# First expert block prepared during routing, and router logits in column groups

## The chip, the cores and the metric

The kernel runs on one core of one Trainium2 chip. The metric is the device time of one execution in microseconds (us); the median of 3 runs of the kernel before is 3233.79 us (3230.36 to 3246.12).

## What is computed

Two layers of a backbone over 1024 latent tokens and 256 context tokens of width 1024. Each layer mixes tokens in three branches, merges them, multiplies by `w_o` and adds the result to `x`. Then comes the part that the change touches: a norm, a router and a mixture of 16 experts.

```python
s = jax.nn.sigmoid((h @ router_w).astype(jnp.float32))   # router_w is 1024 x 16
...
_, eidx = lax.top_k(jnp.where(emask, sb, -jnp.inf), TOP_K)
w = jnp.take_along_axis(s, eidx, axis=-1)
...
def expert_block(args):
    xblk, e = args
    return (jax.nn.silu(xblk @ w1[e]) * (xblk @ w3[e])) @ w2[e]
```

A token goes to 2 experts of its best group of 4. The tokens of an expert are padded to blocks of 128, each block goes through its expert (1024 to 512 to 1024), and the rows are added back by token. Layer 0 routes all 1280 tokens (10 tiles of 128), layer 1 only the 1024 latent ones (8 tiles).

## The kernel before, in words

A layer is a row of stages, each of them one block of five instruction streams with a barrier at its end. The two stages here are `mix_and_route` and `experts`. Arrays in SBUF are views of one arena (`place`, and `part` for fp32r). A product at near-fp32 accuracy is `split_product` (L218 to L220): both sides are split into a rounded part and a remainder, and three fp32r matmuls are summed.

**`mix_and_route`** goes over the token tiles. For tile t, TensorE computes `x @ w_o` in two halves of 512 columns (`product`, 24 matmuls each), VectorE adds it to `x` (`update`, L2201 and L2205) and norms it into `H2` (`norm`, L2218 and L2221), TensorE transposes `H2` (`turn`, L2030), ScalarE copies that to SBUF (`copy_turned`, L2113), and TensorE computes the router logits (`logits`, L2042: 8 matmuls with a 128x128 stationary tile and 16 moving columns). All streams are written out by hand in one loop over i, in which product i runs beside the logits of tile i - 2. For each pair p of tiles ScalarE takes the sigmoid (`score`, L2120), VectorE chooses two experts per token (`mark_groups` from L2230, `choose`, `weigh`), TensorE counts ranks within experts with a triangular matrix (`rank`, L2055 to L2057), VectorE turns ranks into slots (`locate`, ends with the write of `dest` at L2292), and GpSimd scatters token numbers and weights to `slot_info` in HBM (`send`, L2371, four indirect DMAs per pair). GpSimd also takes the remainder of each merged tile (`leave_merged`, L2365), from what ScalarE rounded (`round_merged`, L2108). At the end VectorE and TensorE make `plan`: the expert and the start of each block. Matmuls of the identity (`keep_turning`, L226) fill gaps of TensorE. The weights of the first expert (layer 0), or of the first one and a half (layer 1), are loaded near the end of the stage.

**`experts`** runs the blocks. ScalarE loads a block's token numbers from `slot_info` (`load_tokens`, L2615), GpSimd gathers its rows (`gather`, L2773), TensorE transposes them (`turn_slots`, L2523), ScalarE copies them raw and rounded (`copy_turned`, L2636), VectorE or GpSimd takes the remainder (`leave_turned`, L2763), and TensorE runs `up(0)` (w1), `up(1)` (w3), `turn_gated` (L2559) and `down` (L2571). VectorE splits each expert's weights in four pieces (`split_weights`: cast L2709, subtract L2711). SP loads the next expert's weights; those of expert 1 wait until the first two gathers have landed. In front of the loop stand, one after the other: the loads and gathers of blocks 0 and 1, their transposes and copies, the split of expert 0, and `up` for block 0:

```python
            keep_turning(s, pe, banks[4], 17 if last else 28)
            for n in range(2):
                turn_slots(0, n, n)
                turn_slots(1, n, n)
...
            pe.wait_ge(s_xfirst, 2)
...
            up(0, 0, first, slot)
            pe.wait_ge(s_3c, 1)
            up(1, 0, first, slot)
```

Of the kernel before, what the change touches and what calls it, by code (L numbers as in the profile page):

```python
# [212 lines left out]
RT_TOTAL = RT_ROW + 1  # L213
# [1651 lines left out]
def mix_and_route(s, layer, last):  # L1865
# [21 lines left out]
    rw = place(at, KD, EXP)  # L1887
    rt = place(at + KD * EXP, RT_TOTAL)
    ones = place(at + KD * EXP + RT_TOTAL, P)
    at += KD * EXP + RT_TOTAL + P  # L1890
    tri, thr, iota = rt[:, RT_TRI:RT_TRI + P], rt[:, RT_THR:RT_THR + NT], rt[:, RT_IOTA:RT_IOTA + EXP]
    desc, start = rt[:, RT_DESC:RT_DESC + EXP], rt[:, RT_START:RT_START + EXP]
    upto, row = rt[:, RT_UPTO:RT_UPTO + EXP], rt[:, RT_ROW:RT_ROW + 1]
    free = [at]
# [13 lines left out]
    nb, acc, nbr, cmp, cols, before = cell(8), cell(EXP), cell(EXP), cell(EXP), cell(8), cell(EXP)  # L1908
    info, infof = s["info"], s["info"][:].bitcast(F32)
# [13 lines left out]
    s_ms = sem("chosen_before")  # L1923
    s_pp, s_rk, s_dest = sem("ranks"), sem("ranks_read"), sem("slots_known")
# [5 lines left out]
    s_w0, s_w2 = sem("w13_loaded"), sem("w2_loaded")  # L1930

# [10 lines left out]
    with nc.Block() as block:  # L1942
        @block.sync
        def _(sp):
# [20 lines left out]
            for t in range(NQ):  # L1965
                if t == NQ - 1:
                    if last:
                        sp.wait_ge(s_mm, 2 * NQ)
                        sp.dma_start(w13[:, 1], s["a"]["w13"][layer, 0]).then_inc(s_w0, 16)
                        sp.dma_start(w2, s["a"]["w2"][layer, 0]).then_inc(s_w2, 16)  # L1970
                    else:
                        sp.wait_ge(s_lg, 8)
                        sp.dma_start(w13[:, 0, KD:], s["a"]["w13"][layer, 0, :, KD:]).then_inc(s_w0, 16)
# [3 lines left out]
                sp.wait_ge(s_h2, t + 1 if t < NQ - 1 else NQ + 1)  # L1977
                sp.dma_start(s["h2_rows"][t * P:(t + 1) * P], H2[t % 3]).then_inc(s_hst[t % 3], 16)
# [8 lines left out]
            sp.wait_ge(s_w0, 16)  # L1987
# [8 lines left out]
        def _(pe):  # L1996
# [10 lines left out]
            def product(t, h):  # L2007
# [5 lines left out]
                for k in range(KD):  # L2013
                    if t == 0:
                        pe.wait_ge(s_wlo, h * KD + k + 1)
                    mm = split_product(pe, banks[n % 4][:], (MHI[:, t, k, :], MLO[:, k, t * P:(t + 1) * P]),
                                       (whi[h][:, k, :], wlo[h][:, k, :]), k == 0, k == KD - 1)
                mm.then_inc(s_mm, 1)
# [15 lines left out]
            def logits(t):  # L2034
                if t == 0:
                    pe.wait_ge(s_ld, 64)
                elif t % 2 == 0:
# [22 lines left out]

            for n in range(2 * NW):
                broadcast(n)
# [913 lines left out]
```

## Time and profile before

| what | us |
|---|---|
| profiled execution, device time | 3237.38 |
| its span in the trace | 3235.6 |
| median of 3 runs | 3233.79 |
| PE busy | 3104.6 (96%) |
| DVE busy | 1685.7 (52%) |
| ACT busy | 895.3 (28%) |
| POOL busy | 847.9 (26%) |

PE is TensorE, PEld its weight loads, DVE is VectorE, ACT ScalarE, POOL GpSimd, SP the queue of SyncE. Busy time is an instruction's time on its engine; matmuls are pipelined, so their records overlap and the distance between two starts is the better measure. A fp32 matmul leaves two records. Times in the rows are us from the span's start, except where ns is said.

### The profile page before, as it was taken

Reading aid. Unit: us, or ns where it says so; the run is one execution under the profiler, and the core shown is the slowest. Engines: PE = TensorE matmul, PEld = TensorE weight load, DVE = VectorE, ACT = ScalarE, POOL = GpSimd, SP = SyncE. Lnnn points to the kernel's source line nnn. Section 1 sums busy time; section 2 is a strip of 40 time slices with the busy share of each in tenths; the row PEclk is TensorE's granted clock in tenths of the full one; section 3 lists DMA queues with packets and bytes.
Section 4 is the critical chain, followed back from the end, with each engine's and each line's share of the span. In section 5 each row is a group of like instructions: output and inputs, shape, how many; then the busy total and the mean of one; then the engine's idle time right before and its main releaser. Section 6 shows DMA issues by size and latency. Waiting matters only on the chain. (4 is left out here: it accounts for less than half of the span.)

```text
span 3235.6 us, 46744 instructions
## 1 busy us (share of the span) xinstructions
PE 3104.6 (96%) x16036; PEld 2408.4 (74%) x16037; DVE 1685.7 (52%) x2469; ACT 895.3 (28%) x1693; POOL 847.9 (26%) x536
## 2 busy tenths in 40 slices
PE   7999899999999989999999999899999999999998
PEld 5887787777777877766666888788777877666665
DVE  5473377777622576423554566266222256886640
ACT  4321364111112322222222332265211132222222
POOL 0150000110111225444344023000111122676664
PEclk9999999999999999999999999999999998999999
DMA  6122343444413247756687412242111234898853
GB/s 265 56 88 82 107 121 105 134 138 138 138 58 151 105 155 275 233 164 220 233 299 232 186 76 88 73 144 74 52 44 45 72 122 176 310 340 287 285 168 84
DMA packets 157386, 495.20 MB, mean 153 GB/s; under 512 B 30498, under 2 KB 81314, under 8 KB 134436
## 3 DMA queue, kind: packets, MB, share of 16 engines
q1 hardware_dynamic: 110880, 389.59, 32.7%
q0 software_dynamic: 17568, 59.82, 8.0%
q10 hardware_dynamic: 28804, 43.98, 4.4%
q8 instruction: 87, 1.43, 0.2%
q14 instruction: 47, 0.39, 0.0%
HBM read 417.27 MB, written 76.39 MB: 153 GB/s over the span
## 5 line engine op out<-in xcount | busy, mean ns | idle before, releaser
L218 PE MATMUL wide<-part,part 128*128 128x512 f32 (+2 forms) x2416 | 974.7, 403 | 28.2 <-DVE part L2711 14.7
L220 PE MATMUL wide<-part,part 128*128 128x512 f32 (+2 forms) x2416 | 929.9, 385 | 0.0
L219 PE MATMUL wide<-part,part 128*128 128x512 f32 (+2 forms) x2384 | 915.3, 384 | 0.0
L218 PEld LDWEIGHTS wide<-part,part 128*128 128x128 f32 x2416 | 458.7, 190 | 139.4 <-issue 48.1
L219 PEld LDWEIGHTS wide<-part,part 128*128 128x128 f32 x2384 | 452.9, 190 | 100.5 <-issue 18.4
L220 PEld LDWEIGHTS wide<-part,part 128*128 128x128 f32 x2416 | 457.7, 189 | 91.7
L2709 DVE CAST part<-place 128x2048 fp32r<-128x2048 f32 x128 | 188.5, 1473 | 378.4 <-DMA place<-in_w 371.1
L1851 POOL TENSOR_TENSOR place<-place,place 128x512 f32 (+3 forms) x80 | 105.5, 1318 | 1066.3 <-DVE place L1815 1066.3
L2571 PE MATMUL bank<-place,place 128*128 x832 | 367.6, 595 | 3.9 <-ACT place L2665 2.7
L2711 DVE TENSOR_TENSOR part<-place,part 128x2048 fp32r<-128x2048 f32 x128 | 357.7, 2795 | 4.4
L2571 PEld LDWEIGHTS bank<-place,place 128*128 128x128 f32 x832 | 154.6, 191 | 179.6 <-issue 179.6
L218 PE MATMUL bank<-part,part 128*128 128x512 f32 (+1 forms) x608 | 227.6, 374 | 0.0
L220 PE MATMUL bank<-part,part 128*128 128x512 f32 (+1 forms) x608 | 214.5, 353 | 0.0
L2763 POOL TENSOR_TENSOR part<-place,part 128x512 fp32r<-128x512 f32 x104 | 174.3, 1684 | 128.6 <-ACT part L2636 128.6
L219 PE MATMUL bank<-part,part 128*128 128x512 f32 (+1 forms) x576 | 202.0, 351 | 0.0
L1815 DVE TENSOR_TENSOR place<-wide,place 128x512 f32<-128x512 f32 (+1 forms) x80 | 55.1, 689 | 261.3 <-PE wide L1709 122.0
L1782 DVE SCALAR_TENSOR_TENSOR place<-place,silu,place 128x512 f32<-128x512 f32 x252 | 177.7, 772 | 13.1 <-DMA place<-in_ada_w 13.0
L1748 ACT ACTIVATE place<-wide 128x512 f32<-128x512 f32 x80 | 47.8, 598 | 477.2 <-PE wide L220 477.2
L2671 ACT ACTIVATE place<-bank,toadd 128x512 f32<-128x512 f32 x104 | 71.5, 688 | 268.2 <-PE bank L2571 260.5
L849 POOL TENSOR_TENSOR place<-place,place 128x512 f32<-128x512 f32 x34 | 51.4, 1512 | 337.6 <-DVE place L821 337.6
L1469 DVE CUSTOM_DVE_ANT_0 place<-wide,place 128x640 f32<-128x640 f32 (+1 forms) x144 | 111.6, 775 | 50.9 <-PE wide L1367 50.3
L218 PEld LDWEIGHTS bank<-part,part 128*128 128x128 f32 x608 | 114.8, 189 | 24.6 <-issue 9.2
(290 smaller groups left out, 4009.1 us busy)
## 6 DMA issues: line engine op xcount, KB each, us to landing
place<-in_w SPq DMA_DIRECT2D x118, 1024.0 KB, 11.9
place<-in_w SPq DMA_DIRECT2D x35, 2048.0 KB, 9.6
place<-in_ada_w ACTq DMA_DIRECT2D x72, 512.0 KB, 3.7
place<-in_w_gates SPq DMA_DIRECT2D x32, 640.0 KB, 4.3
place<-in_bias SPq DMA_DIRECT2D x96, 192.0 KB, 3.7
place<-in_ada_w SPq DMA_DIRECT2D x6, 2048.0 KB, 17.5
place<-in_w_rows SPq DMA_DIRECT2D x6, 2048.0 KB, 7.6
place<-in_w_gates SPq DMA_DIRECT2D x16, 768.0 KB, 4.5
```

What stands on the lines that cost most here:

```text
L218: pe.matmul(out, left[0], right[0], start=first, stop=False)
L219: pe.matmul(out, left[0], right[1], start=False, stop=False)
L220: return pe.matmul(out, left[1], right[0], start=False, stop=last)
L1469: dve.tensor_tensor_reduce(out=pr[n % 2][h][:, 0:w], in0=wide[h][:, 0:w], in1=to_add, scale=1.0, scalar=-3e38, op0=ALU.add, op1=ALU.max, a ...
L1782: dve.scalar_tensor_tensor(sums[:, w], pieces[p % 2][:, kk], col, sums[:, w], ALU.mult, ALU.add)\
L1815: dve.tensor_tensor(to, banks[2 * (n % 3) + 1][:, 0:tn], sg[m % 2][:, 0:tn], ALU.mult)\
L1851: pool.tensor_tensor(to, to, prod[c % 2][:, 0:tn], ALU.add).then_inc(s_mg, 1)
L2571: mm = pe.matmul(banks[6 + h][:], gt[:, k, :], w2[:, bass.ds(slot, 1), k, h * 512:(h + 1) * 512] .rearrange("p o n -> p (o n)"), start=k = ...
L2671: act.activation(yb[b][:, h * 512:(h + 1) * 512], banks[6 + h][:], ACT.Copy, scale=weight[b])\
L2709: dve.tensor_copy(whi[:, b, at], w13[:, b, at]).then_inc(s_whi, 1)
L2711: dve.tensor_tensor(wlo[:, b, at], w13[:, b, at], whi[:, b, at].bitcast(F32), ALU.subtract)\
L2763: pool.tensor_tensor(xlo[b][:, at], xraw[b][:, at], xhi[b][:, at].bitcast(F32), ALU.subtract)\
```

## The change

1. **Router logits in column groups.** The router weights are padded from 16 to 32 columns and become the stationary side; four matmuls at a time fill four groups of 32 rows of one PSUM area (`logit_parts`). ScalarE copies the area to SBUF (`copy_parts`), and one more matmul with a 0/1 matrix (`fold`) adds the groups. `logit_parts` of tile i - 2 stands in the middle of the first half of product i, the fold behind it.
2. **Block 0's tokens from ranks.** `locate` also keeps each token's rank within expert 0 plus 1 (`key`). VectorE compares it with 1 to 128 (`mark_slots`), TensorE sums token numbers over that (`list_tokens`), and VectorE writes `togather[0]`. GpSimd gathers block 0 from it in `mix_and_route`, ahead of the last pair's four scatters; TensorE, ScalarE and VectorE turn, copy and split the rows there too (`turn_first`, `copy_first`).
3. **Expert 0's weights are split in `mix_and_route`**, in quarters of 2048 columns: ScalarE rounds all four (`round_first`), GpSimd takes the remainder of two and VectorE of one (`leave_first`); the last quarter's remainder is left to VectorE at the start of `experts`. In layer 1 the load is halved, and the second half and `w2` come behind the store of the last `x` tile; the last tile's `h2` store moves from SP's queue to ScalarE's.
4. **`experts` starts with `up` of block 0.** Only block 1 is loaded and gathered at its start; its transposes stand in the middle of `up(1)` (`turn_second`). In layer 1 the broadcasts of `g2` stand between `up(0)` and `up(1)`. Of the filling matmuls, 8 + 12 + 6 + 7 + 28 (17 in layer 1) become 4 + 6 + 2.

On GpSimd's stream, at the end of `mix_and_route` and the start of `experts` in layer 0, this stood before (`part_10240_8816` is the remainder of the merged tiles, `place_1024_8823` and `_8824` are the rows of blocks 0 and 1):

```order
L2365 TENSOR_TENSOR part_10240_8816<-place_10240_6101,part_10240_49 128x8x128 x2
L2371 DMA slot_info<-info,dest 20608x2 x12
L1942 UNCONDITIONAL_BRANCH
L2754 UNCONDITIONAL_BRANCH
L2773 DMA place_1024_8823<-h_rows,togather 128x1024
L2773 DMA place_1024_8824<-h_rows,togather 128x1024
L2791 MEMSET place_1024_10676 128x1024
```

Now the same place reads so (`part_16384_8878` is the remainder of expert 0's weights):

```order
L2483 TENSOR_TENSOR part_10240_8816<-place_10240_6101,part_10240_49 128x8x128 x2
L2489 DMA slot_info<-info,dest 20608x2 x4
L2496 TENSOR_TENSOR part_16384_8878<-place_16384_8876,part_16384_8879 128x2048
L2489 DMA slot_info<-info,dest 20608x2 x4
L2496 TENSOR_TENSOR part_16384_8878<-place_16384_8876,part_16384_8879 128x2048
L2504 DMA place_1024_8823<-h_rows,togather 128x1024
L2489 DMA slot_info<-info,dest 20608x2 x4
L1966 UNCONDITIONAL_BRANCH
L2886 UNCONDITIONAL_BRANCH
L2905 DMA place_1024_8824<-h_rows,togather 128x1024
```

Two subtracts of 2048 columns and one gather stand between the last three groups of scatters, and one gather is left behind the barrier.

On ScalarE's stream, behind the last norm of layer 0, this stood before (`place_1024_8840` is the last transposed tile, `place_35_8844` the scores):

```order
L2143 ACTIVATE place_7_8865<-eps_col 128x1
L2113 ACTIVATE place_1024_8840<-bank 128x512 x2
L2120 ACTIVATE place_35_8844<-bank 128x32
L1942 UNCONDITIONAL_BRANCH
L2612 UNCONDITIONAL_BRANCH
```

Now it reads so (`place_133_8873` and `_8874` are the copied logit parts, `part_16384_8879` the rounded weights):

```order
L2211 ACTIVATE place_9_8865<-eps_col 128x1
L2182 ACTIVATE place_133_8873<-bank 128x128
L2231 ACTIVATE part_16384_8879<-place_16384_8876 128x2048
L2263 DMA h_rows<-place_1024_8826 128x1024
L2175 ACTIVATE place_1024_8840<-bank 128x512 x2
L2182 ACTIVATE place_133_8874<-bank 128x128
L2188 ACTIVATE place_37_8844<-bank 128x32
L2231 ACTIVATE part_16384_8879<-place_16384_8876 128x2048 x3
```

One quarter of the weights and the `h2` store stand ahead of the copies of the last transposed tile, three quarters behind the last scores.

The diff, cut to its core:

```diff
+            def logit_parts(t):
+                if t == 0:
+                    pe.wait_ge(s_ld, 64)
+                pe.wait_ge(s_tc, 2 * t + 2)
+                if t >= 2:
+                    pe.wait_ge(s_ptc, t - 1)
+                at = P + t % 2 * P
+                for h in range(KD // 4):
+                    for j in range(4):
+                        mm = pe.matmul(banks[6][32 * j:32 * j + 32, at:at + P], rw[:, 4 * h + j, :],
+                                       HT2[t][:, 4 * h + j, :], start=h == 0, stop=h == KD // 4 - 1)
+                mm.then_inc(s_pt, 1)
             def logits(t):
-                pe.wait_ge(s_tc, 2 * t + 2)
+                pe.wait_ge(s_ptc, t + 1)
                 at = t % 2 * EXP
-                for k in range(KD):
-                    mm = pe.matmul(banks[6][:, at:at + EXP], HT2[t][:, k, :], rw[:, k, :], start=k == 0,
-                                   stop=k == KD - 1)
-                mm.then_inc(s_lg, 1)
+                pe.matmul(banks[6][:, at:at + EXP], parts[t % 2], fold, start=True, stop=True).then_inc(s_lg, 1)
...
+            def list_tokens(t):
+                pe.wait_ge(s_oh, t + 1)
+                mm = pe.matmul(banks[5][:, 256:257], onehot[:, t], tokens[:, t:t + 1], start=t == 0, stop=t == NQ - 1)
...
+            def round_first(i):
+                act.wait_ge(s_mm, 2 * NQ)
+                act.wait_ge(s_t, 2 * NQ)
+                act.wait_ge(s_half0[i // 2], 16)
+                at = slice(i * QK, (i + 1) * QK)
+                act.activation(fhi[:, at], fraw[:, at], ACT.Copy).then_inc(s_fhi, 1)
...
+                if i >= 2:
+                    copy_parts(i - 2)
                 if i % 2 and i >= 3:
                     score(i // 2 - 1)
                 if i == NQ - 1:
                     norm_first_half()
+                if i == NQ:
+                    round_first(0)
+                    t = NQ - 1
+                    act.wait_ge(s_h2, NQ + 1)
+                    act.dma_start(s["h2_rows"][t * P:(t + 1) * P], H2[t % 3]).then_inc(s_hst[t % 3], 16)
...
+                do(dve.scalar_tensor_tensor(key[:, 2 * p:2 * p + 2], SB[:, :, 0], 1.0, M[p % 2][:, :, 0], ALU.add, ALU.mult))
...
+            def mark_slots(t):
+                dve.tensor_scalar(onehot[:, t], slots, key[:, t:t + 1], None, ALU.is_equal).then_inc(s_oh, 1)
...
+                if i == NQ:
+                    for t in range(NQ - 2):
+                        mark_slots(t)
...
+            dve.wait_ge(s_list, 1)
+            do(dve.tensor_scalar(wd[:, 0, 0:1], banks[5][:, 256:257], float(TOK), None, ALU.add))
+            dve.tensor_copy(togather[0][:, 0:1], wd[:, 0, 0:1]).then_inc(s_first, 1)
...
+            def leave_first(i):
+                pool.wait_ge(s_fhi, i + 1)
+                at = slice(i * QK, (i + 1) * QK)
+                pool.tensor_tensor(flo[:, at], fraw[:, at], fhi[:, at].bitcast(F32), ALU.subtract).then_inc(s_flo, 1)
+            def gather_first():
+                for q in range(3):
+                    pool.wait_ge(s_xst[q], 16 * len(range(q, NQ, 3)))
+                    pool.wait_ge(s_hst[q], 16 * len(range(q, NQ, 3)))
+                pool.wait_ge(s_first, 1)
+                pool.indirect_dma_start(out=xb, out_offset=None, in_=s["h2_rows"],
+                                        in_offset=bass.IndirectOffsetOnAxis(togather[0][:, 0:1], 0))\
+                    .then_inc(s_xb[0], 16)
...
+                if i == NQ:
+                    leave_first(0)
+                if i == NQ + 2:
+                    leave_first(1)
+                    gather_first()
                 if i % 2 == 0 and i >= 4:
                     send(i - 4)
                     send(i - 3)
...
+            pe.sem_inc(s_tx, 2)
+            up(0, 0, 0, slot_of(0))
             if last:
                 for h in range(2):
                     cols = [s["mod"][:, layer, 5 * KD + 4 * h + j, 0:1] for j in range(4)]
                     broadcast_columns(s, pe, cols, banks[6 + h]).then_inc(s_g2, 1)
+            up(1, 0, 0, slot_of(0), turn_second)
+            if last:
                 pe.wait_ge(s_g2c, 2)
-            keep_turning(s, pe, banks[4], 17 if last else 28)
```

## Rows read from the trace of the kernel before

**Rows 1.** Busy time by stretch, layer 0's loop: PE, PEld, DVE, ACT, POOL, clock, DMA share, GB/s
```profile
1079.80:1093.40 13.60, 13.60 (x73) 11.62 (x72) 7.32 (x19) 4.90 (x8) 2.40 (x1) 1.00 0.32 114
```

**Rows 2.** Timeline of PE, layer 0: start, duration, line, tiles, [idle before <- releaser]
```profile
1157.16 1.85 PE L2042 MATMUL bank<-place,place 128*128 128x16 f32 x16
...
1171.44 1.85 PE L2042 MATMUL bank<-place,place 128*128 128x16 f32 x16
1173.14 0.49 PE L218 MATMUL wide<-part,part 128*128 128x512 f32 x1
...
1183.35 0.38 PE L2056 MATMUL bank<-place,place 128*128 128x16 f32 x2
1183.57 0.39 PE L2057 MATMUL bank<-place,place 128*128 128x32 f32 x2
```

**Rows 3.** The same view, around another stage's product in column groups
```profile
316.52 1.90 PE L280 MATMUL bank<-place,silu 128*2 128x512 f32 x16
...
318.35 0.50 PE L218 MATMUL wide<-part,part 128*128 128x512 f32 x1
```

**Rows 4.** Timeline of ACT, layer 0
```profile
1156.84 1.04 ACT L2108 ACTIVATE part<-place 128x1024 fp32r<-128x1024 f32 x1
...
1182.80 0.20 ACT L2143 ACTIVATE place<-eps_col 128x1 f32<-128x1 f32 x1
```

**Rows 5.** Timeline of DVE, layer 0, and the first row of layer 1's experts
```profile
1131.04 2.13 DVE L2205 TENSOR_TENSOR place<-place,place 128x512 f32<-128x512 f32 x1
...
1185.27 0.69 DVE L2221 TENSOR_TENSOR place<-place,place 128x512 f32<-128x512 f32 x1
...
1187.92 0.17 DVE L2292 CAST dest<-place 128x4 int32<-128x4 f32 x1
1189.66 0.19 DVE L2230 TENSOR_TENSOR place<-place,vec 128x32 f32<-128x32 f32 x1 [1.57 <-ACT place L2120]
...
1196.78 0.17 DVE L2292 CAST dest<-place 128x4 int32<-128x4 f32 x1
...
2748.64 1.23 DVE L2709 CAST part<-place 128x2048 fp32r<-128x2048 f32 x1 [4.36 <-SPq L2459]
```

**Rows 6.** Timeline of POOL, layer 0, and the last scatter of layer 1
```profile
1130.25 2.37 POOL L2365 TENSOR_TENSOR part<-place,part 128x1024 fp32r<-128x1024 f32 x1 [10.84 <-ACT part L2108]
...
1197.22 0.96 POOL L2371 DMA_INDIRECT slot_info<-info,dest  x1 [4.10 <-DVE dest L2292]
...
1201.01 0.98 POOL L2371 DMA_INDIRECT slot_info<-info,dest  x1 [0.30 <-issue]
1209.24 1.88 POOL L2773 DMA_INDIRECT place<-h_rows,togather  x1 [7.24 <-DMA togather<-slot_info]
...
1220.10 2.70 POOL L2784 DMA_INDIRECT acc<-place,toadd  x1 [0.31 <-issue]
1222.26 3.10 POOL L2763 TENSOR_TENSOR part<-place,part 128x512 fp32r<-128x512 f32 x2
...
2742.68 0.97 POOL L2371 DMA_INDIRECT slot_info<-info,dest  x1 [0.30 <-issue]
```

**Rows 7.** Timeline of PE from the barrier to the first `up`, layers 0 and 1
```profile
1205.82 6.49 PE L226 MATMUL bank<-ident 128*128 128x128 f32 x56 [1.88 <-PEq L1942]
...
1218.83 0.78 PE L218 MATMUL wide<-part,part 128*128 x1
...
1222.79 0.40 PE L218 MATMUL wide<-part,part 128*128 x1
...
2748.84 3.48 PE L1861 MATMUL bank<-ident,mod 128*128 128x128 f32 x16 [2.68 <-PEq L1942]
...
2761.50 0.49 PE L218 MATMUL wide<-part,part 128*128 x1 [0.40 <-DVE part L2719]
...
2763.67 0.39 PE L218 MATMUL wide<-part,part 128*128 x1
```

**Rows 8.** Busy time by stretch at the first `up` of layer 0: PEclk, DMA share, GB/s
```profile
1218.00:1220.00 2.00, 0.50 0.82 225
```

More of the change, by code:

```diff
@@ L1893, in mix_and_route @@
     upto, row = rt[:, RT_UPTO:RT_UPTO + EXP], rt[:, RT_ROW:RT_ROW + 1]
+    fold = rt[:, RT_FOLD:RT_FOLD + EXP]
+    slots, tokens = rt[:, RT_SLOT:RT_SLOT + P], rt[:, RT_TOK:RT_TOK + NT]
     free = [at]
@@ L1908, in mix_and_route @@
     nb, acc, nbr, cmp, cols, before = cell(8), cell(EXP), cell(EXP), cell(EXP), cell(8), cell(EXP)
+    parts = [cell(P) for _ in range(2)]
+    key = cell(NT)
     info, infof = s["info"], s["info"][:].bitcast(F32)
@@ L2017, in product @@
                                        (whi[h][:, k, :], wlo[h][:, k, :]), k == 0, k == KD - 1)
+                    if turned is not None and k == KD // 2 - 1:
+                        logit_parts(turned)
                 mm.then_inc(s_mm, 1)
@@ L2071, in _ @@
                 if i < NQ:
-                    product(i, 0)
+                    product(i, 0, i - 2)
+                elif i - 2 < NQ:
+                    logit_parts(i - 2)
                 if i - 2 < NQ:
@@ L2114, in copy_turned, with copy_parts @@
                         .then_inc(s_tc, 1)
+            def copy_parts(t):
+                act.wait_ge(s_pt, t + 1)
+                if t >= 2:
+                    act.wait_ge(s_lg, t - 1)
+                act.activation(parts[t % 2], banks[6][:, P + t % 2 * P:P + t % 2 * P + P], ACT.Copy).then_inc(s_ptc, 1)
             def score(p):
@@ L2180, in _ @@
                     norm_second_half()
+            for q in range(1, 4):
+                round_first(q)
+            copy_first()
+            act.wait_ge(s_fx, 4)
         @block.vector
@@ L2330, in _ @@
                     locate(i // 2 - 2)
+                if i == NQ:
+                    for t in range(NQ - 2):
+                        mark_slots(t)
+            mark_slots(NQ - 2)
+            mark_slots(NQ - 1)
             dve.wait_ge(s_cnt, 1)
@@ L2358, in _ @@
                                    banks[5][0:1, j * P:j * P + 48]))
+            leave_first(2)
+            for h in range(2):
+                dve.wait_ge(s_fx, 2 * h + 2)
+                at = slice(4 * h, 4 * h + 4)
+                dve.tensor_tensor(xlo[:, at], xraw[:, at], xhi[:, at].bitcast(F32), ALU.subtract).then_inc(s_fxlo, 1)
+            dve.wait_ge(s_flo, 3)
+            dve.wait_ge(s_fxlo, 2)
         @block.gpsimd
@@ L2525, in turn_slots, with up @@
                 mm.then_inc(s_tx, 1)
-            def up(a, b, e, slot):
+            def up(a, b, e, slot, between=None):
                 for k in range(KD):
+                    if between is not None and k == KD // 2:
+                        between()
                     if k % PK == 0:
@@ L2786, in add_rows @@
                                         in_=yb[b], in_offset=None, compute_op=ALU.add).then_inc(s_add, 16)
-            for n in range(2):
-                gather(n, n)
+            gather(1, 1)
             for b in range(2):
@@ L2800, in _ @@
                 if n:
-                    gate(0)
                     pool.wait_ge(s_add, 16)
```

149 lines of the change are left out of this document (95 added, 54 removed).

## The prediction

> **What bounds the kernel now.** I read the page first (PE is busy for 96% of the span), then the stretches of the routing loop, then the engines' timelines around the two places where routing ends and the experts begin. In the loop PE has no gap: 13.60 us of a 13.60 us tile [rows 1], at full granted clock, while DVE has 7.32. So a matmul that goes away there is time gained. Between routing and experts PE waits. In layer 0 the last slots are written at 1196.78 + 0.17 = 1196.95 [rows 5], the four scatters that need them run from 1197.22 to 1201.99, the first gather starts at 1209.24 [rows 6], and the first `up` of a block at 1218.83 [rows 7]. In layer 1 the last scatter ends at 2743.65 [rows 6] and the first `up` starts at 2761.50 [rows 7]. These two gaps, 17 and 18 us behind the last scatter, are what parts 2 to 4 of the change can shorten. Behind them PE is nearly always busy, so a start that is earlier by x ends the kernel earlier by about x.
>
> **Part 1, the router.** Before, from the first logits matmul to the next product are 1173.14 - 1171.44 = 1.70 us per tile [rows 2]. Now there are two pieces. For `logit_parts` the nearest rows are eight grouped matmuls of 512 columns: 318.35 - 316.52 = 1.83 [rows 3]. With 128 columns they take 0.46 if time goes by columns and 1.83 if not at all. I take 0.65: a quarter, and an estimate of 0.2 for entering and leaving the mode. The fold is a matmul of 16 columns: 1183.57 - 1183.35 = 0.22 [rows 2], say 0.3 with its switch. So a tile goes from 1.70 to 0.95 and saves 0.75; the bounds are 1.70 - 0.46 - 0.22 = 1.02 saved, and 1.83 + 0.3 - 1.70 = 0.43 lost. 8 tiles of layer 0 and 6 of layer 1 have a product around them: 14 x 0.75 = 10.5 us.
>
> The fold now waits for `copy_parts` on ACT, behind the rounding of the next merged tile. In most tiles that rounding ends before the parts do. In three (the even ones late in each loop) it ends at about 1156.84 + 1.04 = 1157.88 [rows 4], where PE would reach the fold at 1157.16 + 0.65 = 1157.81 [rows 2]; with a copy of some 0.3, between a 0.20 and a 1.04 us ACT row [rows 4], and a hand-over, the fold waits 0.6. Three times that is 1.7. **The loop gives 8.8 us.** The one added DVE instruction per pair (`key`, 0.2 like its neighbours) hides in DVE's spare time of 6 us per tile.
>
> **Parts 2 and 3 in layer 0.** All times are on the clock of the trace of before, as if the loop had not shifted. POOL gets two subtracts of 2048 columns. One of 1024 takes 2.37 [rows 6], so 2 x 2.37 = 4.7 each (not below 2.4 and hardly above 4.7). What matters is what they do to DVE. While POOL's subtract ran from 1130.25 to 1132.62, DVE's add of two SBUF operands took 2.13 [rows 5, 6], against 0.69 for an add of the same shape [rows 5]; it ended at 1133.17, 0.55 behind POOL. It stood still until POOL was done. The trace has no short routing instruction beside a POOL subtract, so its price lies between nothing and the whole 4.7; I take the whole, since the add is the nearest row and most routing instructions too read two SBUF operands.
>
> The Trainium skill says this as a rule (SBUF — State Buffer, section "SBUF: two separate sides"): VectorE and GpSimd share one port pair, and whichever starts first, a GpSimd instruction or a VectorE one with two SBUF inputs, keeps it for its whole length. The add agrees with it, 2.13 against 0.69; by that rule the short instructions stand still too, which is the sum below, and without it the time is that of the first rival.
>
> - ACT ends its last norm at 1183.00 [rows 4], copies parts (0.3) and rounds a quarter (two times 1.04, 2.1): POOL's first subtract runs from about 1185.4 to 1190.2. It meets DVE at 1185.27 [rows 5]. The weighing and locating of pair 3, which ended at 1188.09, now ends near 1192.6. The eight `mark_slots` come next; between 0.19 and 0.69 us each by the rows of DVE, I take 0.3, together 2.4. So choosing for the last pair starts at 1195.2 instead of 1189.66 [rows 5].
> - POOL sends pair 3 (a scatter is (1201.01 - 1197.22) / 3 = 1.26 apart [rows 6], four are 5.0) until 1197.9, and its second subtract takes until 1202.6. DVE needs 1196.95 - 1189.66 = 7.3 from choosing to slots, and is stopped within it for 4.6: slots at 1195.2 + 7.3 + 4.6 + 0.2 = 1207.3.
> - Two more marks, the counts, the sum on PE and two small instructions, 1.9 by their number: `gather_first` starts near 1209.2, where the gather stood before (1209.24 [rows 6]). What the on-chip list saves, POOL's subtracts have used up.
> - The last four scatters come behind it: 1209.2 + 1.1 + 5.0 = 1215.3, against 1201.99. From there to DVE's first split of the experts were 1205.58 - 1201.99 = 3.6, PE's first matmul is at 1205.82 [rows 7]. So the barrier passes near 1219, PE starts `up` at 1219.3, against 1218.83: 0.5 later. The gathered rows, their transposes, copies and remainder lie beside the scatters and end near 1217.5, so they cost nothing while the scatters last that long; without this cover they would bound the start at 1218.
> - Behind the start PE now has `turn_second` (eight transposes, 1.0), and block 1 can wait for its remainders: on POOL a gather, two clears, another gather and an add of 2.70 stand ahead, and two subtracts of 3.10 together follow [rows 6]. That queue began its subtracts 16.7 us behind the barrier before, most of it waiting. I take a wait of 1.5, between 0 and 4.
>
> Layer 0 without the loop: +0.5 + 1.0 + 1.5 = **3.0 us lost**.
>
> **The same in layer 1.** ACT's first quarter here waits for weights that are only asked for once the products are done, so POOL's subtract begins later against DVE. One subtract (4.7) and the gather, marks and list (about 4.5) delay the last scatters by 9.3, from 2743.65 to 2753.0; layer 0's 13.3 and a single subtract's 4.7 bound it. Before, SP with its queue of weights held the barrier [rows 5], 2748.64 - 2743.65 = 5.0 behind the last scatter; that queue is now empty in time, so 3.6 is left: 2756.6, and `up` at 2757 instead of 2761.50: 4.5 gained. Then come: `turn_second` 1.0, the `g2` broadcasts, which stood ahead (3.48 [rows 7], half of that at the full clock, I take 2.0), a wait of 0.5, and the clock. In layer 0 the granted clock was 0.50 (1.2 GHz) when `up` began [rows 8], behind stretches in which PE waited for gathers, and the first nine matmuls took 1222.79 - 1218.83 = 3.96; in layer 1 2763.67 - 2761.50 = 2.17 [rows 7]. With fewer filling matmuls I expect layer 1 like layer 0: 1.8. Together 5.3 - 4.5 = **0.8 us lost**. DVE is ahead by expert 0's split, but expert 1's second half is asked for only when block 1's rows have landed, so that lead buys nothing.
>
> **Sum.** -8.8 + 3.0 + 0.8 = -5.0. The profiled execution took 3237.4, 3.6 above the median, so 3232.4, and on the median's scale 3228.8; I say 3229. A difference of 0.5% is 16 us, about what a measurement of this kernel tells from none.
>
> **Rivals.**
> - *The subtracts hardly stop DVE* (they fall into gaps, or short instructions slip through). Then POOL alone bounds the scatters of layer 0: 1190.2 + 5.0 + 4.7 + 1.1 + 5.0 = 1206, 9 earlier than above, and about as much in layer 1: 3229 - 18 = 3211. For it: no row shows a short instruction stopped. Against it: the stopped add [rows 5, 6]. Chance 0.26.
> - *The fold waits in every tile.* The copy lies on ACT behind a norm that waits for DVE, and each us that it is late stops PE between two products, 14 times. It turns the loop's gain into a loss from 0.75 us of wait; at 2.5 it is 14 x (2.5 - 0.75) = 24.5 lost instead of 8.8 gained: 3229 + 33 = 3262; at 1.5, 3248. For it: three tiles are late already. Against it: they are late by 0.6, and ACT is idle for two thirds of a tile [rows 1]. It is the case that ends slower. Chance 0.10, from 3243 to 3262.
> - *The early start meets a wall*: block 1 waits for gather, transposes and remainders (up to 4 us in each layer), so that the expert stage begins early for nothing; with no loss of the loop: 3229 + 8 = 3237, up to 3243. Chance 0.12.
> - My forecast, 3221 to 3237: 0.52.
>
> **Chances and range.** Faster by over 0.5% (below 3217.6) is the first rival and a little of my case: 0.28. Slower by over 0.5% (above 3250) is most of the second: 0.08. The rest, 0.64, is within. The range reaches from 3206, the first rival with the better bound of the router (14 x 0.27 = 4 more), to 3246; the likeliest case's own range is 3221 to 3237.
>
> **What would show it.** Right: grouped parts and fold of about 1 us per tile; long DVE instructions beside POOL's two subtracts, ending with them; the slots of the last pair 10 us later than before against the end of the products in layer 0; the gather of block 0 about where it was; the barrier behind the last scatters. Wrong: DVE's choosing unbroken beside a subtract; PE idle in front of each fold; first `up` of layer 0 more than 5 us closer to the last pair's scores than the 1218.83 - 1189.66 = 29 us of before.

## The result and the profile after

The changed kernel takes 3244.57 us, the median of 20 runs, against 3233.86 for the kernel before in 20 runs beside them. The ratio is 1.0029, 95% interval 1.0020 to 1.0039: some 9 us slower (the two medians lie 10.7 apart). The forecast was 5 us faster; the time lies in its range, near the upper end, and the sign was wrong.

The page of the changed kernel begins so:

```profile
span 3247.0 us, 46555 instructions
...
PE 3086.6 (95%) x15934; PEld 2378.3 (73%) x15935; DVE 1680.8 (52%) x2488; ACT 913.9 (28%) x1719; POOL 867.3 (27%) x540
```

PE has 18 us less to do than the 3104.6 of before, and the span is 11.4 us longer than 3235.6: what was lost is waiting, and some of the clock. I compare stretches, since single profiles already differ by some us ahead of the places that the change touches. "Products' end" is the end of the last matmul of `x @ w_o`, "first up" the start of block 0's first matmul, "first down" that of its last product. The loops run from the first tile's turning to the turning that follows the last product. All are read from the timelines of PE.

| stretch, us | before | after | forecast of the difference | difference |
|---|---|---|---|---|
| loops of products, both layers | 197.4 | 187.8 | -8.8 | -9.6 |
| layer 0, products' end to first up | 39.9 | 43.6 | +0.5 | +3.7 |
| layer 0, first up to first down | 25.0 | 28.7 | +2.5 | +3.6 |
| layer 1, products' end to first up | 43.8 | 48.3 | -4.5 | +4.5 |
| layer 1, first up to first down | 24.4 | 34.4 | +5.3 | +10.0 |

The loops gave what was forecast. The two starts of the expert stage gave it back twice over, layer 1 above all. Each number is from one profile: in the runs below, stretches that an edit leaves alone differ from those of the change by up to 1.5 us (27.5 for the 28.7 of layer 0, 46.8 for the 48.3 of layer 1).

**The routing's end in layer 0.** Timeline of DVE, after (start, duration, line, operation, tiles, [idle before <- releaser]):

```profile
1179.32 0.69 DVE L2314 TENSOR_TENSOR place<-place,place 128x512 f32<-128x512 f32 x1
...
1180.71 4.87 DVE L2314 TENSOR_TENSOR place<-place,place 128x512 f32<-128x512 f32 x1
...
1192.50 5.08 DVE L2345 TENSOR_TENSOR place<-place,place 128x32 f32<-128x32 f32 x1
...
1202.41 0.17 DVE L2386 CAST dest<-place 128x4 int32<-128x4 f32 x1
...
1208.74 2.29 DVE L2395 TENSOR_TENSOR part<-place,part 128x2048 fp32r<-128x2048 f32 x1
```

Timeline of POOL, after, the same stretch and the last scatters:

```profile
1180.49 4.54 POOL L2496 TENSOR_TENSOR part<-place,part 128x2048 fp32r<-128x2048 f32 x1 [12.31 <-ACT part L2231]
...
1192.99 4.53 POOL L2496 TENSOR_TENSOR part<-place,part 128x2048 fp32r<-128x2048 f32 x1
1205.06 0.98 POOL L2504 DMA_INDIRECT place<-h_rows,togather  x1 [7.54 <-DVE togather L2446]
...
1208.91 2.96 POOL L2489 DMA_INDIRECT slot_info<-info,dest  x1 [0.30 <-issue]
```

One add of 128x512 on DVE takes 0.69 us. Its twin, 1.4 us later, takes 4.87 beside POOL's subtract, and a 128x32 product takes 5.08 beside the second. The slots of the last pair are known at 1202.58, 29.0 us behind the products' end; before it was 18.1 [rows 5]. The gather starts 31.5 us behind that end, against 30.3 before [rows 6]. The scatter of 2.96 us, the third of the last four, runs beside DVE's own subtract of 2.29; the others take 0.96 to 0.98.

**The start of layer 1.** The queue of SP, after:

```profile
2710.82 0.43 SPq L2013 DMA_DIRECT2D place<-in_w  x1
2711.98 0.33 SPq L1993 DMA_DIRECT2D place<-in_w  x1
```

Timeline of ACT, after, then the last scores before:

```profile
2716.76 0.26 ACT L2182 ACTIVATE place<-bank 128x128 f32<-128x128 f32 x1
...
2727.10 1.91 ACT L2231 ACTIVATE part<-place 128x2048 fp32r<-128x2048 f32 x1 [10.09 <-DMA place<-in_w]
...
2728.92 0.58 ACT L2175 ACTIVATE place<-bank 128x512 f32<-128x512 f32 x1
...
2732.16 0.20 ACT L2188 ACTIVATE place<-bank 128x32 f32<-128x32 f32 x1 [0.70 <-PE bank L2085]
```

```profile
2731.10 0.20 ACT L2120 ACTIVATE place<-bank 128x32 f32<-128x32 f32 x1 [2.05 <-PE bank L2042]
```

L2231 rounds the first quarter of expert 0's weights. It waits 10.09 us for them, and the copy of the last turned tile (L2175) stands behind it. So, on the clocks of the two traces, the products end 5.8 us earlier than before (2711.94 against 2717.71), and the last pair's scores are there 1.1 us later: 20.4 us behind the products' end instead of 13.6. Then both of POOL's subtracts stop DVE, and DVE's subtract stops a scatter. Timelines of DVE and POOL, after:

```profile
2732.39 1.28 DVE L2323 TENSOR_TENSOR place<-place,vec 128x32 f32<-128x32 f32 x1 [8.94 <-ACT place L2188]
...
2738.22 4.94 DVE L2348 TENSOR_TENSOR place<-place,place 128x32 f32<-128x32 f32 x1
```

```profile
2752.44 2.90 POOL L2489 DMA_INDIRECT slot_info<-info,dest  x1 [0.30 <-issue]
```

**From the first up to the first down in layer 1.** Timeline of PE, after, then of DVE and of POOL:

```profile
2760.24 0.76 PE L222 MATMUL wide<-part,part 128*128 128x512 f32 x1 [6.20 <-DVEq L2851]
...
2779.46 0.79 PE L222 MATMUL wide<-part,part 128*128 x1 [3.09 <-POOL part L2895]
```

```profile
2766.59 1.23 DVE L2845 CAST part<-place 128x2048 fp32r<-128x2048 f32 x1 [4.22 <-SPq L2611]
```

```profile
2774.42 4.74 POOL L2895 TENSOR_TENSOR part<-place,part 128x512 fp32r<-128x512 f32 x2 [6.26 <-ACT part L2770]
```

The stretches of that window, after, then the first one of before (length, then PE, PEld, DVE, ACT, POOL busy; granted clock; DMA share; GB/s):

```profile
2754.00:2760.00 6.00, 0.04 (x1) 0.00 (x0) 1.89 (x3) 1.70 (x4) 2.30 (x2) 0.86 0.01 0
2760.00:2764.00 4.00, 3.76 (x9) 3.02 (x10) 2.29 (x1) 0.75 (x1) 1.74 (x2) 0.50 0.09 5
...
2768.00:2776.40 8.40, 8.38 (x49) 6.96 (x48) 8.33 (x5) 3.86 (x7) 2.14 (x3) 1.00 1.03 349
2776.40:2779.40 3.00, 0.00 (x0) 0.00 (x0) 3.00 (x2) 0.60 (x1) 3.00 (x2) 0.89 1.09 438
2779.40:2784.00 4.60, 4.54 (x11) 3.58 (x12) 4.10 (x2) 0.00 (x0) 1.98 (x1) 0.50 0.96 394
```

```profile
2761.50:2768.00 6.50, 6.50 (x29) 5.38 (x30) 6.43 (x4) 3.15 (x5) 5.82 (x4) 1.00 0.97 385
```

Twice PE stands still, and twice the granted clock is 0.50 (1.2 GHz) when it goes on: the first nine matmul records take 3.76 us. Before, the clock was 1.00 from the first `up` on, and 29 records took 6.50.

### The profile page after: what moved, and what is told of

Read it like the earlier page. It is cut to its first block and busy times, and to the rows that moved or that the text cites. A ratio compares the mean times of both kernels' runs of the same rounds, so it can differ in the third digit from the quotient of the medians.

```text
span 3247.0 us, 46555 instructions
## 1 busy us (share of the span) xinstructions
PE 3086.6 (95%) x15934; PEld 2378.3 (73%) x15935; DVE 1680.8 (52%) x2488; ACT 913.9 (28%) x1719; POOL 867.3 (27%) x540
## 5 line engine op out<-in xcount | busy, mean ns | idle before, releaser
L2845 DVE CAST part<-place 128x2048 fp32r<-128x2048 f32 x120 | 177.5, 1479 | 394.3 <-DMA place<-in_w 390.1
L2847 DVE TENSOR_TENSOR part<-place,part 128x2048 fp32r<-128x2048 f32 x120 | 335.4, 2795 | 4.1
L853 POOL TENSOR_TENSOR place<-place,place 128x512 f32<-128x512 f32 x34 | 51.4, 1511 | 337.0 <-DVE place L825 337.0
L2901 POOL TENSOR_TENSOR place<-place,place 128x512 f32<-128x512 f32 x52 | 86.4, 1661 | 188.3 <-ACT place L2782 188.3
```

The lines of the kernel that those rows point to most:

```text
L2845: dve.tensor_copy(whi[:, b, at], w13[:, b, at]).then_inc(s_whi, 1)
L2847: dve.tensor_tensor(wlo[:, b, at], w13[:, b, at], whi[:, b, at].bitcast(F32), ALU.subtract)\
L2901: pool.tensor_tensor(gl, h3, sl, ALU.mult).then_inc(s_g, 1)
```

## The experiments

The theory from these rows: the router's gain is real, and four things give it back. (1) POOL's subtracts and DVE's routing stop each other. (2) In layer 1 the weights' first half comes late and holds the last tile. (3) The idle time ahead of the first up costs the clock. (4) Block 1's remainder on POOL comes late. The rivals were that the loop's gain is given back whatever follows, and that some other bound hides each of these. A number such as 0.9970 below is the ratio of a kernel's time to that of the kernel before, from runs side by side, with its 95% interval; "less than the change" compares it with the change's 1.0029. One ten-thousandth of the ratio is 0.32 us; the difference of two of these ratios is uncertain by some 4 to 7 us, so the timelines decide where less is at stake.

**The router alone.** The kernel before with part 1 only, the diff's `logit_parts`, `copy_parts` and fold:

```diff
-                for k in range(KD):
-                    mm = pe.matmul(banks[6][:, at:at + EXP], HT2[t][:, k, :], rw[:, k, :], start=k == 0,
-                                   stop=k == KD - 1)
+                pe.matmul(banks[6][:, at:at + EXP], parts[t % 2], fold, start=True, stop=True).then_inc(s_lg, 1)
```

> The kernel before with the column-grouped router alone (logit_parts, copy_parts and the fold), the rest of the change left out. Theory A (the router gives all that the loops showed, and the loss lies in the other parts): the last products start 4.8 us earlier in each layer, everything behind them stays as before, so 9.6 us less than before: near 3224, ratio 0.997; the other parts together then cost about 20 us of the 10 by which the change is slower. Theory B (the gain of the loop is given back at its end whatever follows, because the scores of the last pair or the weights that are asked for behind the products end the routing): the first up starts where it was before, and the time stays within 2 us of before.

Measured: 0.9970 (0.9957 to 0.9983), some 10 us faster than before. Theory A by the time, and the part on its own is worth having. The loops were 5.3 and 5.0 us shorter. But not everything behind them stayed as before: 4.9 us by the timelines go again between the products' end and the first up of layer 0. Timeline of PE there, this kernel:

```profile
1175.92 0.58 PE L2061 MATMUL bank<-place,place 128*128 128x16 f32 x2 [2.94 <-ACT place L2139]
...
1177.62 3.76 PE L228 MATMUL wide<-ident 128*128 128x128 f32 x16
```

The fold waits 2.94 us for ACT, which copies the parts behind the last norm, and 16 filling matmuls that took 2.03 before (1183.80 there) now take 3.76. In layer 1, where they had taken 3.76 before too, only 0.9 us goes again. The change has the same wait (2.95) with fewer filling matmuls behind it, so its last turning was not delayed by them.

**POOL's subtracts done by DVE behind the plan.**

```diff
-            leave_first(2)
+            for q in range(3):
+                leave_first(q)
...
-                if i == NQ:
-                    leave_first(0)
                 if i == NQ + 2:
-                    leave_first(1)
                     gather_first()
```

> The change, with the two subtracts of the first expert's weights that POOL did inside the routing done by DVE behind the plan instead, beside the third. Theory A (POOL's subtracts and DVE's routing stop each other, 4 to 5 us each time): the DVE instructions of 4.87 and 5.08 us in layer 0 and of 4.94 us in layer 1 fall below 1 us, the first gather starts 7 to 9 us earlier in layer 0 and 4 to 5 us earlier in layer 1; DVE then has 2 x 2.3 us more behind the plan, beside the scatters. The first up starts 5 to 8 us earlier in layer 0 and 3 to 4 in layer 1; in all 5 to 12 us less than the change. Theory B (the start is bound by something else: the gathered rows, the scatters' order, the weights): DVE's long instructions vanish, and the first up moves by less than 2 us in each layer; the time stays within 3 us of the change.

Measured: 0.9966 (0.9955 to 0.9977), 20 us less than the change. In the timelines the first up comes 7.9 us earlier behind the products' end in layer 0 and 6.1 in layer 1: 14 of the 20, the rest is not placed. Timeline of DVE, this kernel, the second half's norm add and the product that had taken 5.08:

```profile
1176.30 0.69 DVE L2314 TENSOR_TENSOR place<-place,place 128x512 f32<-128x512 f32 x1
...
1185.47 0.19 DVE L2345 TENSOR_TENSOR place<-place,place 128x32 f32<-128x32 f32 x1
```

The two had lost (4.87 - 0.69) + (5.08 - 0.19) = 9.1 us in layer 0, and the gather comes 8.9 us earlier; in layer 1 they had lost (1.28 - 0.18) + (4.94 - 0.19) = 5.85. So it was DVE's standing still that counted, more than the place in POOL's queue. The scatters still collide with DVE's subtracts behind the plan. Timelines of DVE and POOL, this kernel:

```profile
1195.48 6.70 DVE L2395 TENSOR_TENSOR part<-place,part 128x2048 fp32r<-128x2048 f32 x3
```

```profile
1191.80 0.97 POOL L2500 DMA_INDIRECT place<-h_rows,togather  x1 [7.43 <-DVE togather L2446]
...
1195.63 2.98 POOL L2490 DMA_INDIRECT slot_info<-info,dest  x1 [0.30 <-issue]
1198.92 1.90 POOL L2490 DMA_INDIRECT slot_info<-info,dest  x1 [0.30 <-issue]
```

**Filling matmuls ahead of the first up.**

```diff
+            keep_turning(s, pe, banks[2], 20)
```

> The change, with 20 filling matmuls behind the four transposes of the first block's rows, in the stretch in which PE stands idle for 6.2 to 6.6 us ahead of the first up. Their result is not used. Theory A (the clock is lost because PE stands idle there): the granted clock of the first 4 us of up is 0.8 or more instead of 0.50, the first half of the first block's product is 1.5 to 2.6 us shorter in each layer, and the time falls by 3 to 5 us. Theory B (the clock is held down by what lay before, or the half behind it waits for POOL's remainder of block 1 anyway): the first product is shorter, but the wait in front of the second is longer by as much, and the time stays within 1.5 us of the change.

Measured: 1.0018 (1.0008 to 1.0028), 3.6 us less than the change, which the two intervals alone don't prove. The stretches of the first up show the mechanism, this kernel:

```profile
1214.00:1218.00 4.00, 3.85 (x17) 3.21 (x18) 2.27 (x1) 0.62 (x1) 1.60 (x2) 1.00 0.06 1
2750.60:2754.00 3.40, 3.40 (x15) 2.81 (x16) 2.04 (x1) 0.48 (x1) 1.45 (x2) 1.00 0.06 1
```

The clock is 1.00 from the start, and from first up to first down it takes 25.3 and 29.3 us instead of 28.7 and 34.4. Of the 3.4 in layer 0, 1.0 is a shorter wait for POOL (0.85 instead of 1.89), which need not come from the filling: the run with expert 1's half last, which changes nothing in layer 0, has 0.85 there too. PE still waits 3.04 us for POOL in layer 1, at full clock behind it.

**The second half of expert 0's weights asked for later** (layer 1).

```diff
+                        sp.wait_ge(s_half0[0], 16)
                         sp.dma_start(w13[:, 1, KD:], s["a"]["w13"][layer, 0, :, KD:]).then_inc(s_half0[1], 16)
```

> The change, with SP waiting in layer 1 for the first half of expert 0's weights (1 MB) before it asks for the second half and w2. Theory A (the transfers of one queue share the bandwidth, so the first half lands late, 15 us after its issue, and ACT's rounding of it holds the turning of the last tile): the first half lands 4 to 6 us earlier, ACT's wait of 10.09 us becomes 4 to 6, the scores of the last pair come 4 to 6 us earlier, and the first up of layer 1 starts 3 to 5 us earlier; the second half lands later but is wanted only behind the plan. The time falls by 3 to 5 us. Theory B (the time of the first half is the latency and the stores ahead of it, or the second half then becomes the late one): the first half lands within 1.5 us of where it did, or the first up does not move although it lands earlier; the time stays within 1.5 us, or rises by 1 to 3 if the second half becomes late.

Measured: 1.0010 (0.9998 to 1.0021). (The first half is 2 MB, not the 1 MB of the expectation.) ACT's wait fell from 10.09 to 9.40 us only, and the first up of layer 1 came 0.6 us earlier: by its timeline theory B. Why the time is lower by more than that, if it is, stays open. It left one transfer that could be in the way: the 2 MB of expert 1 that SP asks for at 2710.82, just ahead.

**Expert 1's half asked for last** (layer 1).

```diff
-                if t == 6:
+                if t == (7 if last else 6):
                     sp.wait_ge(s_lg, 4)
                     sp.dma_start(w13[:, 0, 0:KD], s["a"]["w13"][layer, int(last), :, 0:KD]).then_inc(s_w1, 16)
```

> The change, with SP asking in layer 1 for the first half of expert 1's weights (2 MB) behind w2 instead of just ahead of the first half of expert 0's, nothing else. Theory A (the queue is served in order: what held ACT's rounding for 10.09 us were the 2 MB of expert 1 that stood ahead; the run in which only the second half was asked for later moved it by no more than 0.69): at the 380 GB/s that the queue moves there, the first half lands 5 to 6 us earlier, ACT's wait falls to 4 to 5 us, the scores of the last pair and the first up of layer 1 come 4 to 5.5 us earlier, and the time falls by 4 to 6 us. Theory B (a transfer of that size takes 14 to 16 us however the queue stands): the wait stays above 8 us and the time stays within 2 us of the change.

Measured: 1.0003 (0.9993 to 1.0012), 8.4 us less than the change. Timeline of ACT, this kernel:

```profile
2715.72 1.91 ACT L2231 ACTIVATE part<-place 128x2048 fp32r<-128x2048 f32 x1 [3.23 <-DMA place<-in_w]
```

The wait falls by 6.9 us, and the first up of layer 1 comes 43.0 us behind the products' end instead of 48.3. Theory A: the queue serves what was asked for first. The Trainium skill (DMA: Bandwidth & Descriptors, section "Queues, rings and completion order") says that each ring of a queue is consumed in order; 10.09 against 3.23 us agrees.

**Block 1's remainder on DVE.**

```diff
             for i in range(PIECES):
+                if i == (2 if last else 0):
+                    for half in range(2):
+                        dve.wait_ge(s_xh, 4 + (2 * half + 6))
+                        at = slice(4 * half, 4 * half + 4)
+                        dve.tensor_tensor(xlo[1][:, at], xraw[1][:, at], xhi[1][:, at].bitcast(F32), ALU.subtract)\
+                            .then_inc(s_xl, 1)
                 split_weights(0, 1, i)
...
-                if n:
-                    leave_turned(0, n, n)
-                    leave_turned(1, n, n)
```

> The change, with the remainder of block 1 (two subtracts of 128x512) taken from POOL to DVE: in layer 0 ahead of DVE's split of expert 1, in layer 1 behind the first two of its four pieces. Theory A (the second half of the tail's loss is POOL's subtracts beside DVE's split, 4.74 us for the two in layer 1 against 2.77 before, for which PE waits 1.89 and 3.09 and in layer 1 loses its clock again): PE's wait ahead of block 1 falls below 0.5 us in both layers, the stretch from the first up to the first down shrinks by 1 to 2 us in layer 0 and 3 to 6 in layer 1, and the time falls by 4 to 8 us. Theory B (PE's wait is for ACT's copies, which come at the same time whoever subtracts, or DVE is stopped by POOL's gate instead): the waits shrink by less than 1 us, and the time stays within 2 us, or rises if expert 1's split comes late.

Measured: 1.0002 (0.9992 to 1.0011), 8.7 us less than the change. Timeline of DVE, this kernel, then of PE:

```profile
2768.88 0.69 DVE L2860 TENSOR_TENSOR part<-place,part 128x512 fp32r<-128x512 f32 x1 [1.16 <-ACT part L2770]
2769.86 0.69 DVE L2860 TENSOR_TENSOR part<-place,part 128x512 fp32r<-128x512 f32 x1 [0.29 <-ACT part L2770]
```

```profile
2754.30 0.76 PE L222 MATMUL wide<-part,part 128*128 128x512 f32 x1 [6.24 <-DVEq L2851]
2771.25 0.49 PE L222 MATMUL wide<-part,part 128*128 x1 [0.35 <-issue]
```

Two subtracts of 0.69 us do what took POOL 4.74 beside DVE's split. The wait ahead of block 1 goes from 3.09 to 0.35, and the stretch from first up to first down shrinks by 5.1 us in layer 1 and 1.6 in layer 0. Not all of that is shown to be the edit's: three of the kernels above that leave the remainder on POOL have 33.2 to 33.3 in layer 1 instead of 34.4, and the run before this one, which changes nothing in layer 0, has 27.5 there, with a wait of 0.85. Theory A holds in layer 1; in layer 0 single profiles don't tell.

**Scatters ahead of the gather.**

```diff
                 if i == NQ + 2:
                     leave_first(1)
-                    gather_first()
                 if i % 2 == 0 and i >= 4:
                     send(i - 4)
                     send(i - 3)
+                if i == NQ + 2:
+                    gather_first()
```

> The change, with POOL sending the last pair's four scatters ahead of the gather of block 0. Theory A (the gather ahead of the scatters is worth what it takes off the start: behind them, the gathered rows, their eight transposes, four copies and two subtracts stand between the last scatter and the first up): the scatters end 1.3 us earlier, the gathered rows come 5 to 7 us later, the first up starts 2 to 4 us later in each layer, and the time rises by 4 to 8 us. Theory B (the barrier behind the scatters sets the start): the first up starts 1 us earlier in each layer and the time falls by up to 2 us.

Measured: 1.0019 (1.0009 to 1.0029), not told apart from the change. The last scatters end 5.5 us earlier in layer 0, 2.0 of it because they no longer meet DVE's subtract and the rest because the gather and its list no longer stand ahead; the rows come later, and the first up comes 0.9 and 0.1 us later. Neither theory: gather and scatters bound the start about equally, and gathering ahead of the scatters buys nothing that shows here.

**SP no longer waits for block 1's gather.**

```diff
-                    for q in range(2):
+                    for q in range(1):
                         sp.wait_ge(s_xb[q], 16)
```

> The change, with SP waiting only for the gather of block 0, no longer for that of block 1, before it goes on to expert 1's weights. Theory A (the change moved block 1's gather behind the barrier, and with it SP: expert 1's loads start 12 us later against the products' end than before in both layers, DVE waits 4.22 us in layer 1, and the weights that follow are late by as much): the loads of expert 1 start 7 to 10 us earlier in both layers, DVE's wait is gone, and the time behind the first down shrinks, 3 to 8 us in all. Theory B (the loads are early enough as it is, and what they gain is lost because the gather of block 1 shares the queues with 3 MB of weights): block 1 starts later by 2 us or more, and the time stays within 2 us of the change or rises.

Measured: 1.0051 (1.0033 to 1.0069), slower than the change. Timeline of PE in layer 0, this kernel:

```profile
1233.76 1.97 PE L2661 MATMUL wide<-ident,place 128*128 128x128 f32 x8 [9.36 <-DMA place<-h_rows,togather]
```

Expert 1's weights go out 8 us earlier against the products' end (at 1213.80). POOL then waits 12.30 us for block 1's short list of tokens, its gather goes out at 1221.97, and the rows come so late that PE waits 9.36 us. In layer 1 DVE's wait for SP is gone, and PE waits 3.38 us for those rows. In layer 0 the stretch from first up to first down takes 38.1 us instead of 28.7. Theory B: the weights' delay is the price of getting the rows.

**The mendings together**: the subtracts on DVE, the filling matmuls, expert 1's half last, and SP telling DVE of loaded pieces before it waits for the gathers:

```diff
-                if e == 1:
-                    for q in range(2):
-                        sp.wait_ge(s_xb[q], 16)
...
+                    if e == 1 and i == (PIECES // 2 if last else 0):
+                        for q in range(2):
+                            sp.wait_ge(s_xb[q], 16)
```

> The change with the subtracts on DVE, the filling matmuls ahead of the first up, expert 1's first half asked for behind w2 in layer 1, and SP telling DVE of the pieces of expert 1 that are loaded before it waits for the two gathers. Theory A (the causes are separate and add up: 20 us for the subtracts, 4 for the clock, 5 for the order of the loads, 0 to 2 for SP): 27 to 31 us less than the change, 18 to 22 less than before, ratio about 0.994. Theory B (once the subtracts are gone the rest was hidden behind them or hides the one the other): no faster than the subtracts alone by more than 4 us, ratio 0.9955 or above.

Measured: 0.9951 (0.9938 to 0.9963), 25 us less than the change and 16 less than before. Against the change, the first up comes 7.9 and 9.0 us earlier behind the products' end, and the stretches to the first down are 3.4 and 4.8 shorter. That is 25.1 by the timelines. The sum of the single runs was larger, so theory A holds for the mechanisms and not quite for the sum. One overlap shows. Timeline of DVE at the start of layer 1's experts, this kernel:

```profile
2735.18 2.29 DVE L2847 TENSOR_TENSOR part<-place,part 128x2048 fp32r<-128x2048 f32 x1 [3.38 <-SPq L2601]
```

With the scatters done sooner, the barrier waits for SP's queue, as it did before the change [rows 5].

**Three versions of that kernel.** The remainder of block 1 on DVE as well (as in the diff above):

> The run before this one with the remainder of block 1 on DVE as well. Theory A: PE's waits ahead of block 1 (0.85 and 3.04 us in the run with filling matmuls) vanish, 3 to 4 us less than without it, ratio about 0.993. Theory B (DVE waits for ACT's copies with expert 1's split behind it, and PE then waits at the change of experts): within 1.5 us of the run without it, or slower.

Measured: 0.9947 (0.9932 to 0.9963), the same: theory B. In layer 1 the first down comes 3.1 us earlier behind the first up (in layer 0 1.2 later), and PE then waits 1.70 and 2.44 us for DVE's split at the next expert.

Expert 1's half a tile earlier (`t == (5 if last else 6)`):

> The run with all four mendings (ratio 0.9951), with expert 1's first half in layer 1 asked for one tile earlier instead of behind w2. There the barrier waited 3.38 us for the queue behind the last scatters, because 9 MB were asked for behind the products. Theory A: ACT's wait stays at 3 to 4 us, the barrier follows the last scatter by 3 us, the first up of layer 1 starts 2 to 4 us earlier: ratio 0.994. Theory B (the loads take bandwidth from the tiles' own loads in the loop, or the weights of later experts bound layer 1 anyway): within 2 us of that run, or slower.

Measured: 0.9953 (0.9935 to 0.9970), the same, theory B by the time; DVE's wait for SP fell to 1.06 us and the first up of layer 1 came 1.3 us earlier.

That, and SP not waiting for block 1's gather:

> The run before this one, with SP waiting only for block 0's gather before expert 1's weights. Theory A (the weights of the first experts bound the stage behind the first down): 3 to 8 us less than without it, ratio 0.992. Theory B (contention with block 1's gather): within 2 us or slower, PE's wait ahead of block 1 above 3 us.

Measured: 0.9992 (0.9980 to 1.0004), 13 us slower than without it, as in the kernel with that edit alone: theory B. PE again waits for block 1's rows, 4.92 us in layer 0 and 4.18 in layer 1.

## Why the prediction was wrong

- **The loop: right.** Forecast 8.8, found 9.6. Parts took 0.64 to 0.65 us (0.65 taken), and the fold waited 0.40 in three tiles, two of layer 0 and one of layer 1, instead of 0.6 in three. The rival in which the fold waits in every tile is out.
- **The subtracts against DVE: right, and the largest price.** The forecast took the whole 4.7 us for each that meets DVE; DVE lost 4.2 and 4.9 in layer 0, and in layer 1, where one was charged, 1.1 and 4.8. The slots were to be 10 us later there and were 11.0 later. The rival that priced this at nothing promised 18 us; the run without POOL's subtracts gave 20. The Trainium skill (SBUF — State Buffer, section "SBUF: two separate sides") says that VectorE and GpSimd share a port pair that one of them keeps for a whole instruction: 4.87 and 5.08 us agree.
- **Layer 0's start: mis-sized by 3.2 us.** "Four are 5.0" for the scatters, and 36.4 us from the products' end to their end, became 39.6. The gather was 1.2 later, and one scatter took 2.96 us instead of 0.97, because the subtract that DVE does there stops POOL just as POOL's stop DVE: in the run with the scatters first, where none of them lies beside it, each takes 0.96 to 0.98. I had priced the stop in one direction.
- **Layer 1's start: the largest miss.** "ACT's first quarter here waits for weights that are only asked for once the products are done, so POOL's subtract begins later against DVE." I used the wait as a relief for DVE and gave no price to what stands behind it on ACT: the copies of the last turned tile, and with them the last scores. Forecast 4.5 gained, found 4.5 lost. Of the 9.0 us between them, 6.8 are the scores, 20.4 us behind the products' end instead of 13.6, and 1.9 the scatter that DVE's subtract stops here too. Putting 2 MB behind instead of ahead in the queue gave 5.3 us of that start and 8.4 us of the time; with that alone the kernel is level with the one before (1.0003), not faster.
- **From first up to first down: mis-sized.** For block 1's remainder I took a wait of 1.5 in layer 0 and 0.5 in layer 1; it was 1.89 and 3.09, and in layer 1 the clock fell again behind it. POOL's subtracts meet DVE's split there, the stop I had priced one stage earlier. Moving them saved 8.7 us of the time (at most 6.7 by the timelines) against the 2.0 I had set for both waits. This is the wall of the third rival (up to 4 us in each layer): beyond the forecast it cost 1.1 in layer 0 and 4.7 in layer 1. What that rival lacked was the late start of layer 1. The clock I had charged once, 1.8 in layer 1; it fell there twice, and the filled kernel gets back 5.2 us in that stretch with POOL's wait as it was.
- **SP: half seen.** That expert 1's second half waits for block 1's rows stood in the forecast. That SP also holds back word of the half that is already there, so that DVE waits 4.22 us in layer 1, did not. It was mended only together with the rest, so its price alone is open.

Row by row the table lies off the forecast by -0.8, +3.2, +1.1, +9.0 and +4.7 us, 17.2 in all; by the ratio, between the 5 us of gain forecast and the 9 of loss found, it is 14. Two of the misses have a run of their own: 8.4 for the order of the loads, and 6.7 for the remainder beyond the 2.0 set for it, each uncertain by some 5, so that their adding up to 15.1 is in part luck.

## What to carry to other kernels

When work moves to an engine that looks idle, list what stands behind it in that engine's order, and price its wait by the queue that feeds it: here one rounding that waited 10 us for 2 MB held the last tile's scores. Two engines that stop each other do so in both directions and at every place where their long instructions meet; count each meeting. And the same rows show when not to hurry: weights asked for earlier cost more than they gave, because the gathers came behind them.

## What was not expected of the hardware

- An indirect DMA's issue on POOL took 2.96 us (0.97 alone) beside a 2.29 us subtract of DVE with two SBUF operands, and 2.98 and 1.90 beside three in a row.
- With 4 MB of weights asked for 8 us ahead of it on SP's queue, a gather on POOL's took 11.8 us from its issue (1221.97) to the matmul that waited for its rows (1233.76). Before, with those weights asked for behind the gathers, block 1's took 5.8 (1211.42 to 1217.21).
